# Modulation weights of the first norm in eight chunk pairs, x moved ahead of the weight slots, four output tiles carried together

### Which function is being tuned?

```python
mod = jnp.einsum('bd,dm->bm', jax.nn.silu(c), w_ada[l]) + b_ada[l]
shift1, scale1, gate1, shift2, scale2, gate2 = jnp.split(mod[:, None, :], N_MOD, axis=-1)

h = rms_norm(x, g_norm1[l]) * (1 + scale1) + shift1
proj = jnp.einsum('bsd,dn->bsn', h, w_in[l])
q_sb, k_sb, v_sb, qk_ml, v_ml, o_ml, i_ml, f_ml = jnp.split(proj, cuts, axis=-1)
...
x = x + gate1 * jnp.einsum('bsm,md->bsd', mixed, w_out[l])
```

### Which lines change?

- The host puts the 16 slices in the order shift 0, scale 0, shift 1, scale 1, and so on. The kernel fetches them in eight pairs of 1 MB, six at the start and the last two when pairs 0 and 1 have been used (they take up their semaphores again).
- x, `const` and `vec` are posted on SyncE's queue ahead of the four weight slots; the wait for the modulation weights ahead of slots 2 and 3 is gone.
- VectorE works off pairs 0 and 1, waits for the norm's `rstd`, and then alternates: raw h of chunk c, pair c + 2 with its bias and gain, low part of chunk c.
- ScalarE splits slots 0 and 1 between the squares and the root of the norm, slots 2 and 3 behind the high parts of chunks 0 and 1.
- TensorE carries four tiles along with the chunks: tiles 0 and 1 with chunk c, tiles 2 and 3 and the gates' product with chunk c - 2.
- The first later pair is fetched once all eight pairs have been used (`ada_done` at 8), as before once all four parts had been used.

```diff
@@ -558,6 +558,7 @@
         later_in = sem("later_in")
         ada_in = [sem(f"ada_in{k}") for k in range(4)]
         ada_late_in = [sem(f"ada_late_in{k}") for k in range(2)]
+        ada_chunk_in = ada_in + ada_late_in
         ada_done = sem("ada_done")
         tables_in = sem("tables_in")
         slot_loaded = [sem(f"slot_loaded{s}") for s in range(RING)]
@@ -1037,10 +1038,10 @@
         @block.sync
         def _(sp):
             for s in range(RING):
-                if s == 2:
+                if s == 0:
                     sp.dma_start(const[:, 0:P], consts_d[:, 0:P]).then_inc(x_in, 16)
                     sp.dma_start(vec[:, :], vecs_d).then_inc(const_in, 16)
-                    sp.wait_ge(ada_in[3], 16)
+                    sp.dma_start(x[:, :, :], x_d).then_inc(x_in, 16)
                 sp.dma_start(ring[:, s, :], stream[s]).then_inc(slot_loaded[s], 16)
 
             def load_turns(first, end):
@@ -1158,12 +1159,30 @@
             norm_sums(pe, n_in1, ones)
 
 
-            first_tiles("qk_sb", s_in1, part1)
-            pe.wait_ge(gate_w_parts, 2)
-            for c in range(DC):
+            def gate_part(c):
+
                 h = h_hi[:, c, META:L], h_lo[:, c, META:L]
                 for p, (w, v) in enumerate(three(h, (gate_w[0][:, c, :], gate_w[1][:, c, :]))):
                     last = pe.matmul(ps[0:36, 4, :], w, v, start=c == 0 and p == 0, stop=c == DC - 1 and p == 2)
+                return last
+
+            for c in range(DC + FIRST_LAG):
+                for pair in range(2):
+                    chunk = c - FIRST_LAG * pair
+                    if not 0 <= chunk < DC:
+                        continue
+                    for s in (2 * pair, 2 * pair + 1):
+                        if chunk == 0:
+                            split_wait(pe, "qk_sb", TURN["qk_sb"], s)
+                        if s == 0:
+                            pe.wait_ge(h_split, s_in1.q0 + chunk + 1)
+                        last = part1(s, chunk, s)
+                        if chunk == DC - 1:
+                            last.then_inc(slot_used, 1)
+                    if pair:
+                        if chunk == 0:
+                            pe.wait_ge(gate_w_parts, 2)
+                        last = gate_part(chunk)
             last.then_inc(gates_ready, 1)
             pe.wait_ge(later_in, 16)
             tile = 0
@@ -1185,7 +1204,7 @@
                 else:
                     for i in range(n):
                         for s in range(RING):
-                            if tile >= 2:
+                            if tile >= RING:
                                 wait(pe, win_taken, tile - 3)
                                 tile1(name, TURN[name] + i, s, s)
                             tile += 1
@@ -1992,33 +2011,32 @@
 
         @block.scalar
         def _(act):
-            def fetch_modulation(k):
-                first, n = ADA_PARTS[k]
-                act.dma_start(ada_w[:, first:first + n, :], ada_d[:, first:first + n, :]).then_inc(ada_in[k], 16)
-
             act.dma_start(silu_c, c_d).then_inc(vec_in, 16)
-            fetch_modulation(0)
-            fetch_modulation(1)
+            def fetch_chunk(c):
+                act.dma_start(ada_w[:, 2 * c:2 * c + 2, :], ada_d[:, 2 * c:2 * c + 2, :]).then_inc(ada_chunk_in[c % 6], 16)
+
+            for c in range(6):
+                fetch_chunk(c)
+            act.dma_start(const[:, P:], consts_d[:, P:]).then_inc(later_in, 16)
             act.wait_ge(vec_in, 16)
             act.activation(silu_c, silu_c, ACT.Silu).then_inc(silu_c_ready, 1)
-            act.dma_start(x[:, :, :], x_d).then_inc(x_in, 16)
-            fetch_modulation(2)
-            fetch_modulation(3)
-            act.dma_start(const[:, P:], consts_d[:, P:]).then_inc(later_in, 16)
-            for s in range(2):
-                split_slot(act, TURN["qk_sb"], s)
+            exp_log(act)
             act.wait_ge(const_in, 16)
             act.activation(gate_w[0], vec[:, VEC["w_gates"]:VEC["w_gates"] + DC * 36].rearrange("p (a b) -> p a b", b=36),
                            ACT.Copy).then_inc(gate_w_parts, 1)
-            exp_log(act)
             act.wait_ge(x_in, 32)
             for k in range(DC):
                 norm_square(act, n_in1, lambda c: xf[:, c, :], k)
+            for c in range(6, DC):
+                act.wait_ge(ada_done, c - 5)
+                fetch_chunk(c)
+            for s in range(2):
+                split_slot(act, TURN["qk_sb"], s)
             norm_root(act, n_in1, 0, 1.0 / D, 0)
             for c in range(DC):
                 high_normed(act, s_in1, c, lambda c: mod[:, c:c + 1])
-            for s in range(2, RING):
-                split_slot(act, TURN["qk_sb"], s)
+                if c < 2:
+                    split_slot(act, TURN["qk_sb"], 2 + c)
             act.wait_ge(later_in, 16)
             for dst, src in ((ident_b, ident), (hidden_b, cst("hidden")), (late_b, cst("late")),
                              (sums_r.rearrange("p a b -> p (a b)"), cst("sums", 2 * P))):
@@ -2026,7 +2044,7 @@
 
 
             def fetch_late(k):
-                act.wait_ge(ada_done, max(4, k + 3))
+                act.wait_ge(ada_done, max(DC, k + DC - 1))
                 act.dma_start(ada_late[:, k % 2], ada_d[:, 2 * DC + 2 * k:2 * DC + 2 * k + 2, :])\
                     .then_inc(ada_late_in[k % 2], 16)
 
...
@@ -2833,22 +2851,38 @@
                 last.then_inc(ada_done, 1)
 
             def modulate_late(k):
-                dve.wait_ge(ada_late_in[k % 2], 16 * (k // 2 + 1))
+                dve.wait_ge(ada_late_in[k % 2], 16 * (k // 2 + 2))
                 modulate(2 * DC + 2 * k, ada_late[:, k % 2], 2)
 
+            def modulate_chunk(c):
+
+                dve.wait_ge(ada_chunk_in[c % 6], 16 * (c // 6 + 1))
+                for j in range(2):
+                    last = dve.scalar_tensor_tensor(ada_w[:, 2 * c + j, :], ada_w[:, 2 * c + j, :], 1.0, silu_c, ALU.mult, ALU.mult,
+                                                    accum_out=mod_sum[:, DC * j + c:DC * j + c + 1])
+                last.then_inc(ada_done, 1)
+                dve.wait_ge(ada_done, c + 1)
+                o = VEC["b_ada"] + c
+                dve.tensor_tensor(mod[:, c:2 * DC:DC], mod_sum[:, c:2 * DC:DC], vec[:, o:o + 2 * DC - c:DC], ALU.add).then_inc(mod_ready, 1)
+                dve.wait_ge(mod_ready, 2 * c + 1)
+                dve.scalar_tensor_tensor(gains[:, 0, c:c + 1], mod[:, DC + c:DC + c + 1], 1.0, col("g_norm1", c), ALU.add, ALU.mult)\
+                    .then_inc(mod_ready, 1)
+
             dve.wait_ge(silu_c_ready, 1)
-            for k in range(4):
-                first, n = ADA_PARTS[k]
-                dve.wait_ge(ada_in[k], 16)
-                modulate(first, ada_w[:, first:first + n, :], n)
-            dve.wait_ge(ada_done, 4)
+            dve.wait_ge(const_in, 16)
+            for c in range(2):
+                modulate_chunk(c)
             dve.wait_ge(x_in, 32)
-            dve.wait_ge(const_in, 16)
-            modulation(0, 2 * DC).then_inc(mod_ready, 1)
-            dve.wait_ge(mod_ready, 1)
-            modulated_gain(0, "g_norm1")
-            dve.wait_ge(mod_ready, 2)
-            split_normed(dve, s_in1, lambda c: xf[:, c, :], lambda c: gains[:, 0, c:c + 1], lambda c: mod[:, c:c + 1])
+            dve.wait_ge(rstd_ready, n_in1.g0 + 1)
+            for c in range(DC):
+                if c >= 2:
+                    dve.wait_ge(h_split, s_in1.q0 + c - 1)
+                dve.wait_ge(mod_ready, 2 * c + 2)
+                dve.scalar_tensor_tensor(h_tmp[:, c % 2, 0:SEQ], xf[:, c, :], gains[:, 0, c:c + 1], rstd1[:, n_in1.g0 % 2, :],
+                                         ALU.mult, ALU.mult).then_inc(*((h_raw, 1) if c < DC - 1 else (normed, 1)))
+                if c + 2 < DC:
+                    modulate_chunk(c + 2)
+                low_part(dve, s_in1, c, h_tmp[:, c % 2, 0:SEQ], META, lambda c: mod[:, c:c + 1])
             for k in range(DC):
                 modulate_late(k)
             for k in range(2):
...
@@ -3778,7 +3812,9 @@
     a = {k: np.asarray(v) for k, v in inp.items()}
     f32 = np.float32
 
-    ada = np.ascontiguousarray(a["w_ada"][0].T.reshape(6 * DC, P, D).transpose(1, 0, 2))
+    ada = a["w_ada"][0].T.reshape(6 * DC, P, D).transpose(1, 0, 2)
+    by_chunk = [half * DC + c for c in range(DC) for half in range(2)]
+    ada = np.ascontiguousarray(ada[:, by_chunk + list(range(2 * DC, 6 * DC))])
     w_in = a["w_in"][0]
     eu = a["expert_u"][0].reshape(NKEYS, P, DC, P).transpose(0, 3, 2, 1).reshape(NKEYS, P, SLOT)
     ev = a["expert_v"][0].reshape(NKEYS, P, SLOT)
```

More of the change, by code:

```diff
@@ L521, in blocks @@
             return a.rearrange("p (b n) -> p b n", n=P)
-        ADA_PARTS = ((0, 5), (5, 5), (10, 4), (14, 2))
+        FIRST_LAG = 2
         D_SCORES = (0, 1, 0, 0)
@@ L2072, in _ @@
                 if name == "v_ml":
-                    act.wait_ge(ada_done, 4 + 2 * DC)
+                    act.wait_ge(ada_done, 3 * DC)
```

(6 more changed lines are left out.)

### What does the profiler show before the change?

One profiled execution on the slowest core, in us unless ns is written; L12 is line 12 of the kernel. 1 busy time (PEld: TensorE's weight loads), 2 busy tenths in 40 slices (PEclk: granted clock), 3 DMA queues, 4 the chain that ended last, 5 costly groups with the idle time before them and its releaser, 6 DMA issues.

```text
span 3030.9 us, 48323 instructions
## 1 busy us (share of the span) xinstructions
PE 2876.7 (95%) x17653; PEld 2564.0 (85%) x17653; DVE 2265.4 (75%) x3936; ACT 1454.2 (48%) x2591; POOL 922.3 (30%) x538
## 2 busy tenths in 40 slices
PE   5998999998999999999999999889999999989998
PEld 3776679998998888888888788789999987889996
DVE  5667724999988787888888436569887677598886
ACT  3347433445983333333333434466555547565553
POOL 2420233675005454455555231131110240211110
PEclk9998999999999999999999999999999999999999
DMA  7620122555669999999999311036555330155561
GB/s 300 236 71 1 59 97 93 166 174 173 229 240 375 334 341 338 338 345 349 348 349 334 112 63 50 29 79 169 151 143 143 100 105 8 46 155 153 156 154 56
DMA packets 199651, 542.63 MB, mean 179 GB/s; under 512 B 18352, under 2 KB 75696, under 8 KB 195120
## 3 DMA queue, kind: packets, MB, share of 16 engines
q1 hardware_dynamic: 78048, 272.00, 26.5%
q0 software_dynamic: 50112, 159.47, 17.2%
q10 hardware_dynamic: 71312, 108.83, 10.7%
HBM read 500.40 MB, written 39.85 MB: 178 GB/s over the span
## 4 chain that ended last, share of the span: by engine, by line
PE 66%; DVE 13%; issue 11%; ACT 6%; DMA 2%; POOL 2%; ACTq 0%; SPq 0%; POOLq 0%; DVEq 0%
PE ps L1463 18%; PE ps L1761 14%; PE ps L1400 9%; PE ps L1794 8%; PE ps L1131 7%; ACT arena L2262 2%; POOL w_lo L2736 2%; PE ps L1181 2%; PE ps L1512 2%; PE ps L1647 1%; ACT arena L2290 1%; PE ps L1532 1%; DVE arena L3154 1%; PE ps L1969 1%; DMA vec<-vectors 1%
## 5 line engine op out<-in xcount | busy, mean ns | idle before, releaser
L2736 POOL TENSOR_TENSOR w_lo<-ring,w_hi 128x1024 fp32r<-128x1024 f32 x164 | 424.1, 2591 | 905.9 <-ACT w_hi L913 905.8
L913 ACT ACTIVATE w_hi<-ring 128x1024 fp32r<-128x1024 f32 x364 | 381.6, 1054 | 424.7 <-PE ps L1463 240.0
L1463 PE MATMUL ps<-w_hi,arena_r 128*128 128x512 f32 x1536 | 425.2, 395 | 0.0
L1400 PE MATMUL ps<-h_hi,w_hi 128*128 128x384 f32 x1024 | 354.5, 346 | 0.0
L1400 PE MATMUL ps<-h_lo,w_hi 128*128 128x384 f32 x1024 | 347.9, 340 | 0.0
L1400 PE MATMUL ps<-h_hi,w_lo 128*128 128x384 f32 x1024 | 345.5, 337 | 0.0
L1463 PEld LDWEIGHTS ps<-w_hi,arena_r 128*128 128x128 f32 x1536 | 288.1, 188 | 67.0
L3242 DVE TENSOR_TENSOR w_lo<-ring,w_hi 128x1024 fp32r<-128x1024 f32 x188 | 228.6, 1223 | 127.3 <-ACT w_hi L913 126.2
L2749 POOL DMA_INDIRECT arena<-u_rows,arena x128 | 192.2, 1501 | 366.8 <-DVE arena L3229 345.5
L2749 POOL DMA_INDIRECT arena<-v_rows,arena x128 | 206.3, 1612 | 175.1 <-DVE arena L3235 145.2
L1463 PE MATMUL ps<-w_lo,arena_r 128*128 128x512 f32 x768 | 241.0, 396 | 0.0
(11 more groups left out here) (400 smaller groups left out, 7181.5 us busy)
## 6 DMA issues: line engine op xcount, KB each, us to landing
ring<-weight_stream SPq DMA_DIRECT2D x460, 512.0 KB, 4.3
gates<-arena ACTq DMA_DIRECT2D x12, 2048.0 KB, 7.3
arena<-gates ACTq DMA_DIRECT2D x31, 768.0 KB, 16.1
arena<-ffn_out SPq DMA_DIRECT2D x36, 512.0 KB, 4.0
arena<-w_modulation ACTq DMA_DIRECT2D x17, 1024.0 KB, 6.9
early_acts<-arena ACTq DMA_DIRECT2D x64, 192.0 KB, 2.9
arena<-early_acts ACTq DMA_DIRECT2D x32, 384.0 KB, 7.4
arena<-weight_stream SPq DMA_DIRECT2D x44, 256.0 KB, 3.1
```

Source lines behind the costliest of these rows:

```text
L913: act.activation(w_hi[:, s, :], ring[:, s, :], ACT.Copy).then_inc(hi_ready, 1)
L1400: last = pe.matmul(ps[:, bank, 0:ND], w, v, start=c == 0 and p == 0, stop=c == DC - 1 and p == 2)
L1463: last = pe.matmul(ps[:, Y_BANKS[b][half], :], a[u], w[v][:, half * BANK:(half + 1) * BANK], start=first and p == 0, stop=final and p == 2)
L2736: pool.tensor_tensor(w_lo[:, s, :], ring[:, s, :], w_hi[:, s, :], ALU.subtract)\
```

### How fast was the old version?

| what | value |
|---|---|
| time, median of 3 runs | 3029.3 us (3028.84 to 3034.97) |
| the profiled execution: its time, and its span | 3032.82 us, 3030.9 us |
| mean granted TensorE clock | 0.985 |
| TensorE busy over the span | 2876.7 us (95%) |
| VectorE, ScalarE, GpSimd busy | 2265.4, 1454.2, 922.3 us |
| DMA from 10 to 20 us | 16 engines busy all the time, 423 GB/s |
| `vec` landed, x landed (2112 KB, posted at 6.13 us) | 25.0 us, 25.6 us |
| first matmul with h | 40.80 us |
| product for the gates done | 59.3 us |

### What was predicted before the run?

It took the chain from h through the later pairs' fetches and sums to tile 7's eviction to bound the first stage, not TensorE. h +13, gates -1.3, later pairs -1.5: about +10 us, 3039 us, range 3028 to 3048.

### What happened to the run time?

Change in run time: +0.49%.

The changed kernel takes 3043.2 us (3039.7 to 3047.7, 5 runs) beside 3029.3 us before: the ratio is 1.0049, with a 95% interval of 1.0038 to 1.0060. The profiled execution took 3042.7 us with a span of 3040.8 us. A second set of runs of both kernels gave 3046.0 beside 3031.1 us, ratio 1.0053 (1.0037 to 1.0068). So it is slower by 0.5%, 14 to 15 us.

The account below looks back on a forecast made before the run.

Parts of the forecast that it names:

- Direction and bottleneck: First projection stage: VectorE's loop completes h at 63 us, 13 us later, and the kernel loses what this chain loses.
- x and rstd: Start of the kernel: x lands at about 14.5 us instead of 25.6, rstd comes at about 28, 10 us earlier.
- The loop: VectorE's chunks of h: six at 4.4 us and two at 1.5, 29.4 us, plus 6 us beside GpSimd splits.
- TensorE's backlog: TensorE behind the last chunk of h: 33 matmuls left, giving back 1.3 us of the wait for the gates.
- The later pairs: Later modulation slices: weight slots loaded earlier give them about 1.5 us of bandwidth back.
- What ends the stage is not TensorE: End of the first projection stage: h, later pairs fetched and summed, then tile 7's eviction end it; TensorE waits 5.6 us.
- tiles 2 and 3, carried along: TensorE in the first stage: carrying these tiles with the chunks saves time that it then waits; no size given.
- The size: Whole kernel: +13 - 1.3 - 1.5, about +10 us, 3039 us predicted.

### Why was the prediction right or wrong?

**The main cause.** The measured loss of 0.49% (3043.2 against 3029.3 us) comes from one moment: ScalarE gets the product for the gates at 72.5 us (74.8 in a second profile) instead of 59.3. In its program order the evictions, the splits for the next tiles and the fetches from the third later pair of modulation slices on all stand behind it. The first matmul of the next stage came 32 to 39 us behind that moment in all eleven profiles, and TensorE is nearly always busy from there on. The strongest evidence is a run in which one product alone changed its place: in the kernel before, with the gates' product put behind four tiles instead of two, the gates came at 72.0 us, the next stage began at 105.4 instead of 98.3, and the kernel took 3043.3 us, ratio 1.0048 (1.0035 to 1.0061). Its rival, that four tiles in flight cost by themselves (TensorE stands still for 5.7 us with no slot split), does not carry the loss: the changed kernel with only two tiles ahead of the gates has no such wait, its gates came at 69.8 us, and it still measured 1.0038 (1.0025 to 1.0051). Over all kernels the ratio rises with the gates' moment: 0.9980 at 54.7 us, 1.0014 and 1.0026 at 66.6 and 66.5, 1.0040 and 1.0038 at 69.0 and 69.8, 1.0048 to 1.0053 at 72.0 to 74.8, 1.0054 at 79.8. The one kernel that falls out of this row is the one in which two fetches were posted ahead of the wait for the gates: 1.0032 (1.0020 to 1.0044) at 74.7 us.

**What holds the moment late in the changed kernel** is three things, each taken off in a run: the first two alone, the third beside two tiles.
- VectorE's slice sums inside the loop over h. With 12 of them cut to 1/16, gates at 66.5 us and a ratio of 1.0026 (1.0013 to 1.0038) instead of 1.0049 to 1.0053: 7 to 8 us.
- TensorE's four tiles ahead of the end of the gates' product. With two tiles again, gates at 69.8 us and 1.0038 (1.0025 to 1.0051): 3 to 5 us, not clear of noise, as the intervals overlap.
- GpSimd's splits of slots 2 and 3 beside that loop. With two tiles, moving them behind it took the ratio from 1.0038 to 1.0014 (1.0003 to 1.0025): about 7 us, with intervals that just meet. The gates came 3.2 us sooner, so the profiles account for half of this.

With all three off, gates at 54.7 us and a ratio of 0.9980 (0.9969 to 0.9991). That run leaves most of the work of 12 sums out, so it bounds what the earlier x can be worth; with all sums done, no run came out faster than the kernel before.

**Direction and bottleneck: right.** The prediction held that VectorE's loop would complete h about 13 us later and that this delay would pass to the next stage. h was complete at 61.9 us, 11.7 us later (13.15 in a second profile), and the next stage began 7.8 us later (13.4 in the second).

**x and rstd: right.** It put x at 14.5 us and `rstd` at 28; squares began at 15.0, and `rstd` was done at 27.0.

**The loop: right in its sum, in part by errors that offset.** Forecast 29 us for the chunks and 6 for GpSimd; measured from 27.0 to 61.9, 34.9 us. The undisturbed chunk took 4.0 us rather than 4.4 (raw parts start at 41.4, 45.4, 49.4). The last two took 2.2 rather than 1.5, as ScalarE's high part is now waited for in each (0.79 us idle). GpSimd lengthened two sums to 3.38 and 3.35 us from 1.22, and an operation on 128x2 elements to 2.18 from 0.16: 2.16 + 2.13 + 2.02 = 6.3 us. The Trainium skill, page "SBUF — State Buffer", section "Who interferes with whom", says that a VectorE instruction with two SBUF inputs contends with a GpSimd instruction that reads SBUF, and that the port pair they share is an exclusive lock. The trace agrees, down to an operation of 64 columns that took 2.40 us beside a split and 0.22 without.

**TensorE's backlog: this step failed.** The prediction had 33 matmuls left behind the last chunk of h and 1.3 us given back. The gates came 10.6 us behind h, against 9.1 before; at 0.23 us each those are some 45 matmuls. The lag of two chunks was counted, but not that TensorE was itself behind: it had done 12 matmuls by 45.5 us, at a granted clock of 0.55 from 30 to 40 us and 0.66 from 40 to 50, and was without a gap from there to 72.5. The term was +1.5 and not -1.3. In the second profile it was +2.3 (74.8 - 63.4 = 11.4).

**The later pairs: mis-sized, and not one number.** The prediction gave them 1.5 us back. From the gates to the next stage the kernel before took 38.9 us and the changed one 33.5 and 36.9, so 5.4 and 2.1 us came back. In the first profile this made up for the missed backlog; in the second it did not.

**"What ends the stage is not TensorE": only half right.** That tiles 2 and 3, carried along, save TensorE's time was said to turn into waiting. In fact carrying four tiles brings a wait of its own: all four slots stay in use until the gates are nearly done, ScalarE's splits stand behind its wait for them, so no slot is split for the fifth tile, and TensorE stood still for 5.7 us (72.5 to 78.2), then ran the next 12 matmuls at 0.43 us each. With the third and fourth later pair fetched ahead of the gates, the wait for tile 7's eviction was only 0.7 us, and the next stage began at 106.6 all the same. Two paths of nearly equal length end this stage, and taking off one shows the other.

**The size: too small by 4 us, and no proof of its terms.** +10 us was forecast and +14 measured. By the second profile the terms at the next stage are 13.15 (h) + 2.34 (backlog) - 2.08 (later pairs) = 13.4 us; the forecast's were 13 - 1.3 - 1.5. There the 3.6 us on the backlog are most of the gap. By the first profile they are 11.7 + 1.5 - 5.4 = 7.8 us, below the forecast. The forecast of +10 lies inside this spread of one kernel, so it would be luck to read its closeness as a sign that the terms were right: that of the backlog had the wrong sign in both profiles.

**Left open.** In the first profile 7.8 us at the next stage stood against 9.9 at the end of the span. An issue of a transfer on ScalarE's queue near 922 us took 14.2 us there and TensorE waited 2.1 us behind it. The kernel before with its gates moved has the same issue of 14.2 us and a wait of 2.2 us, and lost 4.6 us between the next stage and the end, so this loss does not need the new transfers; whether it follows from the shift in time or from chance was not settled.

### What carries over to other kernels?

Before moving work forward, look for the event that lets an in-order engine go, here one small product that evictions, splits and fetches all stand behind, and ask when it will come: with the product behind four tiles instead of two, and nothing else moved, the kernel lost 0.48%. A transfer that arrives 11 us earlier is worth nothing if the sums that used to run during the transfers then stand one by one between the chunks that another engine waits for: h came 11.7 us later. And carrying as many tiles as there are weight slots leaves no slot to split ahead for the next one.

### What did the runs show of the hardware?

- Beside a GpSimd split a VectorE operation took 2.0 to 2.2 us longer than alone, whatever its own size: 3.38 us for 128x1024, 2.40 for 128x64 and 2.18 for 128x2 elements, against 1.22, 0.22 and 0.16. A small operation between the large ones loses as much as a large one.
- While VectorE was full, TensorE got six matmuls at a time, with 3.0 and 1.9 us of idling between, and went back and forth between its two clocks: after 10.9 us of idling the starts were 0.43 us apart at 36 us, 0.23 at 42, 0.43 again from 42.6 to 49, and 0.23 from there on, where it had no more gaps. The granted clock was 0.55 from 30 to 40 us and 0.66 from 40 to 50. The Trainium skill, page "TensorE: Matmul & The Clock Gate", section "Wait — 56ns, not 53.3ns?", gives 427 ns from start to start at 1.2 GHz for 512 columns, which the trace agrees with, and 216 ns at 2.4 GHz, where this trace has 232.
- A small transfer that stood on its queue behind large ones landed late: `const` of 64 KB took 17.4 us to land behind two weight slots before, and 3.0 us at the head of its queue after; `vec` of 316 KB, next behind it, 22.9 and 6.2 us. In both kernels ScalarE's queue was moving modulation slices at the same time, in larger transfers before than after, and no run tells the two differences apart.
